# Encoder block with a mixture of experts: q through SBUF, casts in pieces, and expert results gathered instead of scattered

### What is the reference?

```python
# x: (8, 4096, 1024) float32; per sequence:
h = rmsnorm(x)
q, k, v, cb, cc, cx, g_attn, g_conv = split(h @ w_in)      # 512,128,128,512,512,512,1024,1024
q, k = partial_rope(rmsnorm(q)), partial_rope(rmsnorm(k))  # 8 q heads, 2 kv heads, 64 wide
attn = windowed_gqa(q, k, v, sink)                         # |i-j| <= 128, a sink per head
conv = cb * conv3_centred(cc * cx)
x = x + (sigmoid(g_attn) * (attn @ w_a) + sigmoid(g_conv) * (conv @ w_c)) @ w_out
h2 = rmsnorm(x)
# top-1 of 4 groups, then top-2 of its 8 experts; 32 experts, hidden width 256
y = silu(h2 @ w_gate[e]) * (h2 @ w_up[e]) @ w_down[e]      # for each chosen expert e
x = x + sum over the two experts of gate * y
```

### What does the change do?

It copies q out of PSUM to SBUF on ScalarE (`qf`), and q's square, normalization and rope use double buffers; the q normalization and the q transposes are placed later in their engines' orders. Each expert's cast is cut into four pieces of 32 rows, with packets of 2048 bytes written, spread over nine places of an iteration. The hidden tile's transposes stand in the middle of the next block's gate/up product. Token rows are gathered eight blocks ahead (six before), result buffers are eight (four before). SyncE stores the results of each block as one contiguous piece, empty slots included, and in the tail GpSimd gathers the rows by index, two gathers for each token tile, into six buffers (four before). VectorE works out these indices during blocks 8 to 15. Of the x2 tiles 17 (22 before) are loaded ahead of the tail, eight of them before the block loop. Cut to its core:

```diff
 def q_proj(s, j):
-    pq = bank(("q", i), "dve_qxn", 2 * i + 2)
+    pq = bank(("q", i), "act_qcp", i + 1)
 def q_square(s, j):        # ScalarE
     e.activation(out=sq, in_=F_of[("q", i)][:, :], func=AF.Square).then_inc(sem["act_qsq"], 1)
+    if i >= 2:
+        e.wait_ge(sem["dve_qxn"], 2 * (i - 2) + 2)
+    e.activation(out=qf[i % 2], in_=F_of[("q", i)][:, :], func=AF.Copy).then_inc(sem["act_qcp"], 1)
 def q_norm(s, j):          # VectorE
-    if i >= 1:
-        e.wait_ge(sem["pool_qrope"], i)
+    e.wait_ge(sem["act_qcp"], i + 1)
     if i >= 2:
+        e.wait_ge(sem["pool_qrope"], i - 1)
         e.wait_ge(sem["pe_qT"], i - 1)
-    q3 = F_of[("q", i)][:, :].rearrange("p (h d) -> p h d", h=8)
+    q3 = qf[i % 2].rearrange("p (h d) -> p h d", h=8)
...
-                q_norm(n, 0)
                 q_reduce(n, 1)
                 masks(i1, 3)
                 h_norm(it + 2, 1)
-                q_norm(n, 1)
                 conv(it, 0)
                 conv(it, 1)
+                q_norm(n, 0)
                 attn_norm(i1, 1)
                 conv(it, 2)
                 conv(it, 3)
+                q_norm(n, 1)
...
-    e.dma_start(out=web_d[rows, :], in_=we_l[rows, :])                     # 128 rows, 2 per iteration
+    e.dma_start(out=web_d[rows, :].rearrange("r (c n) -> r c n", c=6),
+                in_=we_l[:, rows, :].rearrange("c r n -> r c n"))          # 32 rows, 9 per iteration
...
 def gate_up(t):
     for k in range(8):
+        if k == 4 and t >= 1:
+            hid_transposes(t - 1)
         ins = e.matmul(psb[1 + t % 2][:, :], lhsT=XT[t % 3][:, k, :], rhs=Wge[w][:, k, :], ...)
 for t in range(NB):
     gate_up(t)
-    if t >= 1:
-        hid_transposes(t - 1)
     token_transposes(t + 2)
...
 # GpSimd
-for t in range(1, NB + 1):
-    if t + NCH - 1 < NB:
-        weights(t + NCH - 1)
-    results(t - 1)                       # indirect scatter of 128 rows to y_d
-    if t + XR - 1 < NB:
-        tokens(t + XR - 1)
+for t in range(NB):
+    tokens(t + XR)
+    weights(t + NCH)
+...
+for i in range(NT):
+    for c in range(2):
+        k = 4 * (i // 2) + 2 * c + i % 2
+        e.indirect_dma_start(out=ab[r][:, c, :], out_offset=None, in_=y_d[:, :],
+                             in_offset=bass.IndirectOffsetOnAxis(ap=ypos[:, k:k + 1], axis=0), ...)
 # SyncE
+def results(t):
+    e.dma_start(out=y_d[b * 128:(b + 1) * 128, :], in_=yb[t % YR])
...
-    e.dma_start(out=ab[r], in_=y_d.rearrange("(c i p) d -> i p c d", c=2, p=128)[i])
+for n in range(X2N, NT):
+    e.wait_ge(sem["dve_o"], 2 * (n - X2N) + 1)
+    e.dma_start(out=x2p[n], in_=out[n * 128:(n + 1) * 128, :])
```

More of the change, by code:

```diff
@@ L28 @@
 CL = NB // NCH
[L29 to L32, removed]
+XR = 8
+YR = 8
+X2N = 17
+CR = 6
 SEMS = """
@@ L39 @@
 pe_u act_cc dve_u pool_halo
-pe_q act_qsq dve_qred pool_qrs dve_qxn pool_qrope pe_qT act_qT
+pe_q act_qsq act_qcp dve_qred pool_qrs dve_qxn pool_qrope pe_qT act_qT
 pe_s act_exp dve_mask pe_pv dve_att pe_aT act_aT
@@ L46 @@
 pe_cnt dve_nbb pe_pst dve_row dtokg dve_hi pe_idx dve_widx dve_idx ph2
-dw0 dw1 dw2 dw3 dw4 dw5 dxb0 dxb1 dxb2 dxb3 dxb4 dxb5
-pe_xT act_xT dve_xT pe_gu act_tg dve_hid pe_hidT act_hidT pe_y act_y dve_y dys0 dys1 dys2 dys3
-dx2p dx2w dab0 dab1 dab2 dab3 dve_o dout
+dw0 dw1 dw2 dw3 dw4 dw5 dxb0 dxb1 dxb2 dxb3 dxb4 dxb5 dxb6 dxb7
+pe_xT act_xT dve_xT pe_gu act_tg dve_hid pe_hidT act_hidT pe_y act_y dve_y dys0 dys1 dys2 dys3 dys4 dys5 dys6 dys7
+dx2p dx2q dx2w dab0 dab1 dab2 dab3 dab4 dab5 dve_o dout dve_ypos pool_xbz
 """.split()
@@ L94, in build_nc @@
     w_r = din("w_r", [128, 8 * 36])
-    we_l = din("we_l", [NE * 128, 6144])
+    we_l = din("we_l", [6, NE * 128, 1024])
     g1b_d = din("g1b", [128, D])
@@ L111, in build_nc @@
     tok_d = nc.dram_tensor("tok_scr", [NE * S, 2], BF16).ap()
-    y_d = nc.dram_tensor("y_scr", [2 * S, D], F32).ap()
-    ARENA = 106000
+    y_d = nc.dram_tensor("y_scr", [NB * 128, D], F32).ap()
+    ARENA = 106400
     with contextlib.ExitStack() as es:
@@ L148, in build_nc @@
         row_i = A0.alloc(1, F32).bitcast(I32)
+        dall = A0.alloc(4 * NS, F32)
+        ecol = A0.alloc(NE, F32)
+        ystep = A0.alloc(NE, F32)
+        ypos = A0.alloc(4 * NS, F32).bitcast(I32)
         A0.off += A0.off & 1
@@ L168, in build_nc @@
         Win = A.alloc(8 * PW).rearrange("p (k n) -> p k n", k=8)
+        hT = [A.alloc(8 * T).rearrange("p (k n) -> p k n", k=8) for _ in range(2)]
+        xt = [late.bitcast(F32), A.alloc(D, F32)]
+        g1b = A.alloc(D, F32)
         Wa = A.alloc(4 * D).rearrange("p (k n) -> p k n", k=4)
@@ L172, in build_nc @@
         Wr = A.alloc(8 * 36).rearrange("p (k n) -> p k n", k=8)
-        hT = [A.alloc(8 * T).rearrange("p (k n) -> p k n", k=8) for _ in range(2)]
-        xt = [late.bitcast(F32), A.alloc(D, F32)]
         xres = [A.alloc(D, F32) for _ in range(2)]
-        g1b = A.alloc(D, F32)
         g2b = A.alloc(D, F32)
@@ L192, in build_nc @@
         ksq = sq[:, 0:256].rearrange("p (j n) -> p j n", j=2)
-        xr = A.alloc(128, F32).rearrange("p (h c) -> p h c", h=8)
+        qf = [A.alloc(512, F32) for _ in range(2)]
+        xr = [A.alloc(128, F32).rearrange("p (h c) -> p h c", h=8) for _ in range(2)]
         xg = A.alloc(128, F32).rearrange("p (h c) -> p h c", h=8)
@@ L231, in build_nc @@
         rs2 = [st[:, 22 + r:23 + r] for r in range(2)]
-        ssq = st[:, 24:32]
-        rsq = st[:, 32:40]
+        ssq = [st[:, 24:32], st[:, 48:56]]
+        rsq = [st[:, 32:40], st[:, 56:64]]
         ssk = st[:, 40:44]
@@ L239, in build_nc @@
         M.off += M.off & 1
+        assert M.off == persist_end
+        x2p = [M.alloc(D, F32) for _ in range(X2N)]
+        early = M.alloc((XR + 3) * 1024)
+        xb = [early[:, r * 1024:(r + 1) * 1024] for r in range(XR)]
+        XT = [early[:, (XR + r) * 1024:(XR + r + 1) * 1024].rearrange("p (k n) -> p k n", k=8) for r in range(3)]
         wflat = M.alloc(NCH * 6144)
@@ L243, in build_nc @@
         Wall = [wflat[:, w * 6144:(w + 1) * 6144] for w in range(NCH)]
[L244 to L249, removed]
+        yflat = M.alloc(YR * 2048)
+        yb = [yflat[:, r * 2048:(r + 1) * 2048].bitcast(F32) for r in range(YR)]
+        ab = [a.bitcast(F32).rearrange("p (c d) -> p c d", c=2) for a in [yflat[:, r * 4096:(r + 1) * 4096] for r in range(YR // 2)] + [early[:, 0:4096], early[:, 4096:8192]]]
+        x2p += [wflat[:, r * 2048:(r + 1) * 2048].bitcast(F32) for r in range(NT - X2N)]
         tg = [M.alloc(256) for _ in range(2)]
@@ L528, in _ @@
                 a_transposes(i1)
+                gates(it, 2)
                 q_transposes(n, 0)
-                gates(it, 2)
-                q_transposes(n, 1)
                 router(p)
@@ L536, in _ @@
                 gates(it, 4)
+                q_transposes(n, 1)
                 branches(it, 2)
@@ L810, in _ @@
                 conv_tap(it, 3)
+                gate_tanh(it, 2)
                 qT_copy(n, 0)
-                gate_tanh(it, 2)
-                qT_copy(n, 1)
                 gate_tanh(it, 3)
                 gate_tanh(it, 4)
+                qT_copy(n, 1)
                 gate_tanh(it, 5)
@@ L918, in q_reduce @@
                 e.wait_ge(sem["act_qsq"], i + 1)
-                if i >= 1:
-                    e.wait_ge(sem["pool_qrs"], i)
-                e.tensor_reduce(out=ssq, in_=sq.rearrange("p (h d) -> p h d", h=8), axis=AX.X, op=ALU.add).then_inc(sem["dve_qred"], 1)
+                if i >= 2:
+                    e.wait_ge(sem["pool_qrs"], i - 1)
+                e.tensor_reduce(out=ssq[i % 2], in_=sq.rearrange("p (h d) -> p h d", h=8), axis=AX.X, op=ALU.add).then_inc(sem["dve_qred"], 1)
             def q_norm(s, j):
@@ L1084, in dests @@
                 e.wait_ge(sem["dve_dst"], s + 1)
-                step(e.tensor_reduce(out=dst_f, in_=dtmp.rearrange("p c j e -> p (c j) e"), axis=AX.X, op=ALU.add))
+                step(e.tensor_reduce(out=dall[:, 4 * s:4 * s + 4], in_=dtmp.rearrange("p c j e -> p (c j) e"), axis=AX.X, op=ALU.add))
                 if s >= 2:
                     e.wait_ge(sem["dtok%d" % (s % 2)], 64 * (s // 2))
-                e.tensor_copy(out=dst_i[s % 2], in_=dst_f)
+                e.tensor_copy(out=dst_i[s % 2], in_=dall[:, 4 * s:4 * s + 4])
                 step(e.tensor_tensor(out=mcum, in0=mcum, in1=msel[:, 0, :], op=ALU.add))
@@ L1118, in later_constants @@
                 e.tensor_copy(out=iotaf, in_=cmoe[:, 480:608])
+                e.tensor_copy(out=ecol, in_=cmoe[:, 609:641])
                 e.tensor_copy(out=iotap, in_=cmoe[:, 608:609]).then_inc(sem["const_dve"], 1)
@@ L1201, in _ @@
             e.tensor_copy(out=i3[:, :, 0:1], in_=w3[:, :, 0:1]).then_inc(sem["dve_widx"], 1)
+            g32 = cnt_s[:, 0:NE]
+            step(e.scalar_tensor_tensor(out=g32, in0=psb[0][:, 32:64], scalar=128.0, in1=ecol, op0=ALU.mult, op1=ALU.subtract))
+            e.memset(ystep[:, 0:1], 0.0)
+            step(e.tensor_tensor(out=ystep[:, 1:NE], in0=g32[:, 1:NE], in1=g32[:, 0:NE - 1], op=ALU.subtract))
```

(113 more changed lines are left out.)

15 lines of the change are left out of this document (6 added, 9 removed).

### What did one profiled run look like?

How to read it: one execution, slowest core, us unless ns; L and a number is a source line. 1 busy time by engine, 2 the same in 40 slices (tenths; PEclk the granted TensorE clock), 3 DMA queues, 4 the chain that set the end, 5 groups by cost and what they waited for, 6 DMA issues and landing times.

```text
span 1940.8 us, 34389 instructions; the slowest of 8 cores (1791.2 to 1940.8 us)
## 1 busy us (share of the span) xinstructions
PE 1448.7 (75%) x9858; PEld 935.3 (48%) x9858; DVE 832.4 (43%) x1877; ACT 643.9 (33%) x1262; POOL 717.5 (37%) x1067
## 2 busy tenths in 40 slices
PE   2689998998897888998888988178778878874000
PEld 2366666666565566666566656033334333331000
DVE  3245544444444445444445444233333333333356
ACT  1334434433433444433334422033333333331000
POOL 4332423423422333423333421356556555551000
PEclk8677877877777787878777877577777777776555
DMA  9997758767756636645724632196766657475999
GB/s 196 188 132 131 85 85 116 83 93 110 87 89 109 90 66 129 96 80 109 118 50 96 120 71 50 50 352 228 248 189 218 217 195 263 158 255 169 301 346 380
DMA packets 86083, 298.38 MB, mean 154 GB/s; under 512 B 25707, under 2 KB 29164, under 8 KB 80000
## 3 DMA queue, kind: packets, MB, share of 16 engines
q0 software_dynamic: 47936, 167.49, 41.3%
q1 hardware_dynamic: 33360, 111.91, 22.2%
q10 hardware_dynamic: 4608, 16.78, 2.1%
HBM read 389.99 MB, written 143.16 MB: 275 GB/s over the span
## 4 chain that ended last, share of the span: by engine, by line
PE 57%; DMA 11%; issue 9%; DVE 6%; ACT 5%; POOL 4%; another core or an unknown queue 4%; SPq 1%; DVEq 0%; ACTq 0%; POOLq 0%
PE ps L415 13%; PE ps L583 8%; PE ps L439 7%; DMA arena<-y_scr 6%; PE ps L325 5%; PE ps L602 5%; PE ps L336 4%; PE ps L429 3%; PE ps L426 3%; DMA arena<-h_scr,arena 3%; PE ps L364 2%; DMA arena<-w_in 2%; PE ps L305 2%; POOL arena L1319 2%
## 5 line engine op out<-in xcount | busy, mean ns | idle before, releaser
L415 PE MATMUL ps<-arena 128*128 128x256 bf16 x2048 | 309.9, 318 | 48.2 <-DVE arena L934 48.2
L415 PEld LDWEIGHTS ps<-arena 128*128 128x128 bf16 x2048 | 228.1, 113 | 102.6 <-issue 50.6
L1341 POOL TENSOR_TENSOR arena<-arena 128x256 bf16<-128x256 f32 x128 | 92.7, 724 | 418.3 <-DVE arena L990 418.3
L583 PE MATMUL ps<-arena 128*128 128x512 bf16 x768 | 233.5, 460 | 0.0
L602 PE MATMUL ps<-arena 128*128 128x512 bf16 x384 | 122.2, 451 | 86.2 <-ACT arena L846 47.1
L742 ACT ACTIVATE arena<-ps 128x512 bf16<-128x512 f32 x128 | 76.3, 596 | 294.8 <-PE ps L415 251.9
L325 PE MATMUL ps<-arena 128*128 128x256 bf16 x1024 | 151.6, 313 | 22.2 <-DMA arena<-w_in 14.3
L1244 DVE SCALAR_TENSOR_TENSOR arena<-arena,ps 128x256 f32<-128x256 bf16 x96 | 40.5, 422 | 284.3 <-ACT arena L856 200.4
L990 DVE SCALAR_TENSOR_TENSOR arena<-arena,ps 128x512 f32<-128x512 bf16 x128 | 88.0, 688 | 163.8 <-PE ps L429 150.2
L1442 POOL DMA_INDIRECT arena<-web_scr,arena x96 | 94.8, 987 | 153.8 <-PE ps L602 127.2
L583 PEld LDWEIGHTS ps<-arena 128*128 128x128 bf16 x768 | 87.6, 114 | 130.0 <-issue 130.0
(11 more groups left out here) (196 smaller groups left out, 2477.6 us busy)
## 6 DMA issues: line engine op xcount, KB each, us to landing
web_scr<-we_l POOLq DMA_DIRECT2D x32, 1536.0 KB
arena<-x SPq DMA_DIRECT2D x64, 512.0 KB, 6.2
arena<-y_scr SPq DMA_DIRECT2D x32, 1024.0 KB, 13.5
out<-arena SPq DMA_DIRECT2D x32, 512.0 KB
arena<-out SPq DMA_DIRECT2D x32, 512.0 KB, 21.3
out<-arena ACTq DMA_DIRECT2D x32, 512.0 KB, 7.6
h_scr<-arena SPq DMA_DIRECT2D x32, 256.0 KB
arena<-w_in POOLq DMA_DIRECT2D x3, 2048.0 KB, 66.2
```

The costliest lines, as they stand in the source:

```text
L415: ins = e.matmul(pg[:, half * 256:(half + 1) * 256], lhsT=Win[:, k, base + m * 128:base + (m + 1) * 128], rhs=hT[s % 2][:, k, :], start=(k ...
L583: ins = e.matmul(psb[1 + t % 2][:, :], lhsT=XT[t % 3][:, k, :], rhs=Wge[w][:, k, :], start=(k == 0), stop=(k == 7))
L1341: e.tensor_tensor(out=mergedT[:, m, :], in0=m12[m % 2][:, 0:256], in1=m12[m % 2][:, 256:512], op=ALU.add).then_inc(sem["pool_merge"], 1)
```

### How fast was the old version?

| what | us |
|---|---|
| median of 3 runs | 1930.54 (1911.25 to 1950.9) |
| span of the profiled execution, slowest core (3) | 1940.8 |
| spans of the 8 cores in it | 1791.2 to 1940.8 |
| TensorE busy | 1448.7 (75%) |
| VectorE, GpSimd, ScalarE busy | 832.4, 717.5, 643.9 |
| last matmuls of the block loop, core 3 | about 1770 |

### What did the forecast say?

TensorE was taken to set the time up to the last projection, its waits to cost the block loop, and moved bytes the tail: 1930 - 30 (q wait) - 55 (loop) + 5 (tail) - 5 (stage change) = 1845 us, range 1775 to 1895.

### Faster or slower?

The edit saved 8.4% of the run time.

| | before | after |
|---|---|---|
| median of 4 runs, us | 1920.89 (1880.84 to 1950.9) | 1752.74 (1728.71 to 1782.99) |
| ratio, 95% interval | | 0.9164 (0.9001 to 0.9326) |
| profiled execution, slowest core, us | 1940.8 | 1727.2 |

The change is faster by 8.4%, clear of its interval.

The account below looks back on a forecast made before the run.

Parts of the forecast that it names:

- 55 us of 96 us of waits: Block loop: mid-product hidden transposes and earlier gathers take 55 us of TensorE's waits on hidden tile, issue and token gathers.
- 17 MB more would fit: Block loop: stores write 50 MB instead of 34 MB; DMA shares of 0.72 and 0.63 leave room.
- 5 us longer: Tail: bound by moved bytes at 344 GB/s; more x2 tiles (15 against 10) make it 5 us longer.
- The strongest way to the other side: Tail gathers at 212 to 246 GB/s cost 70 us, stores delay loop gathers 30: 2000 us; slower by over 2%, 0.05.
- The early clears: Stage change between projections and block loop: clearing early saves 5 us.

### Why the change gained twice what was forecast

**The main cause.** Two parts made most of the gain. The median fell by 168 us (1920.89 to 1752.74); in undisturbed runs the kernel went from a mean of 1894 us to 1728.7 and 1742.9 us, 158 less. Copying q out of PSUM, so that its bank no longer waits for the q normalization, is worth about 64 us: with the q path alone put back the undisturbed runs took 1797.9 and 1802.8 us, and the first stage grew from 1052.8 to 1112.6 us on cores 4 to 7 and from 1077.5 to 1144.2 us on cores 0 to 3. Getting token rows earlier, with GpSimd free of the result stores and six blocks of lead made eight, is worth about 50 us of the block loop and 74 us in undisturbed runs: with the old order and depth alone they took 1807.5 and 1811.3 us, the loop went from 395.6 to 446.7 us on cores 4 to 7, and TensorE's wait for token rows from 0.9 to 91.0 us on core 4. The place of the hidden tile's transposes shows nothing in the one undisturbed run without it (1737.5 us). With all three put back the time is 0.9856 (0.9643 to 1.0069) of that before.

**The block loop.** The forecast was 55 us of 96 us of waits. On cores 4 to 7 of the two profiles it was 462.5 - 395.6 = 67 us, nearly the size forecast, but for other reasons: the forecast read the waits on core 3 (over 510 us, not the 480 that it names), where the copy of the hidden tile and issue led with 47.1 and 39.0 us and the token gathers had 10.0. On cores 4 to 7 it was the gathers, 85.5 us on core 4 and 47 to 79 on the others. The placement of the transposes alone was 6 us there, the gathers 51.

This is the second step that failed, and on the slowest core it is the larger one. In a second profile of the kernel before, at clocks of 0.87 to 0.90 on all cores, the slowest core (1890.7 us) had a loop of 532 us, and the slowest after (1727.2 us) has 398. Of the 163.5 us between them the loop gave 135, where the forecast had 55, and the first stage 56; the tail took 27 back. The old order and depth of the gathers, put back alone, made the loop 42 us longer on core 0 and 51 on cores 4 to 7. With q path, gather order and placement all put back the slowest core's loop was 463 us, so the other 69 us, as far as one profile of each kernel shows, came from the rest of the change: the contiguous stores, the eight result buffers or the x2 loads that no longer run beside the blocks, and on that core a longer front, stage change and tail (18, 15 and 35 us) took them back. In six profiles with contiguous stores no loop was over 466 us. The forecast took its wait rows from one core of a disturbed half, at a clock of 0.77 to 0.78, did not ask what limits the other half, and had no term for the long loops of one half.

**Stores and DMA room.** That 17 MB more would fit was right so far that no stall for a result buffer shows; but the DMA share rose to 0.89 at 294 GB/s, and TensorE now waits 55.0 us for weights on core 4. This is the largest wait left in the loop; when the hidden transposes were put back, 28 us less were waited for weights. The critical chain of core 0 after has such stretches (start, us), five in the loop with 107 us in all:

```profile
1233.90 23.41 DMA arena<-web_scr,arena
...
1384.13 23.48 DMA arena<-web_scr,arena
...
1466.48 23.76 DMA arena<-web_scr,arena
```

**The tail.** Forecast 5 us longer, measured 12 on cores 4 to 7 and 27 between the slowest cores of the two undisturbed profiles (160.5 to 187.1). Core 5, tail of before and then of after:

```profile
1641.00:1816.00 175.00, 0.02 (x1) 0.00 (x0) 82.77 (x65) 0.60 (x1) 1.11 (x2) 0.50 0.95 318
```

```profile
1515.00:1706.00 191.00, 0.46 (x3) 0.00 (x0) 82.99 (x65) 0.60 (x1) 66.01 (x64) 0.50 0.93 309
```

318 GB/s for 175 us are 55.7 MB, 309 for 191 are 59.0 MB. Five more x2 tiles of 0.52 MB are 2.6 MB, 8.5 us at 309 GB/s, and the lower rate makes 5 us more (55.7 MB at 309 GB/s are 180 us). The strongest way to the other side, gathers at 212 to 246 GB/s in the tail, did not come: with the index gathers of 4 KB rows the tail moved 309 to 318 GB/s, and GpSimd's 64 issues took 66 us of 191.

**The stage change.** 5 us shorter was forecast; it is 56.0 before and 58.6 after. The early clears saved nothing that shows.

**Casts.** The forecast gave them nothing, and alone put back they moved no stage of cores 4 to 7 by more than 1.5 us. The undisturbed runs were 23 us longer in the mean (1750.2 to 1770.1 us), which leaves open whether they give something on cores 0 to 3.

### What carries over to other kernels?

Price a recurring TensorE wait by the wait plus what the first matmuls behind it lose: compare the same group of matmuls right behind the wait and some microseconds later. Take stores out of a queue that must issue gathers ahead, and deepen the gathers' lead: with the old order and depth TensorE waited 91 us for token rows, with the new ones 0.9. How much each of the two gives is not shown; in the kernel with the old ones GpSimd waited 13.5 us for the stores' data and 146.6 us at the weight gathers. The page "DMA: Bandwidth & Descriptors" of the Trainium skill, section "SWDGE vs HWDGE vs iDMA", gives the same division, plain transfers to SyncE or ScalarE and irregular ones to GpSimd; once a store is contiguous it can leave. Before forecasting an 8-core kernel, read the waits on one core of each half of the chip, and check that neither half ran at a lower clock.

### What did the hardware show that was not expected?

- In each profile of the kernel before the cores 0 to 3 or 4 to 7, not always the same, had loops up to 80 us longer, with ScalarE standing up to 6.7 us before its copy of the hidden tile (96.0 us in 20 waits, with "remote" as what ended them); in one of them the transposes that it reads had ended 3.6 us before it started. The profile names no cause. With the q path, the order of gathers and the hidden transposes as before, but contiguous stores, eight result buffers and no x2 loads paced by the blocks, all eight cores had loops of 459 to 466 us. Which of these did it wasn't tried, and the total of that kernel was within 1.4% of before's.
- The chain of the slowest core after holds single stretches of 23 us of a gather of weights, at a DMA share of 0.89, though no wait of TensorE for weights in that loop was longer than 5.1 us.
